# Moving the fetches of a gate's weight granules from SyncE's DMA queue to ScalarE's, in the main loop of a two-layer decoder step

## The chip, the cores and the metric

The kernel runs on one core of one Trainium2 chip. The metric is device time in microseconds, the median of three runs. Engines: PE (TensorE), ACT (ScalarE), DVE (VectorE), POOL (GpSimd) and SP (SyncE, which only issues DMAs here). SP and ACT each have a DMA queue of their own; until the change nearly all loads go out on SP's.

## The reference, cut to what matters

One inference step of a short-convolution layer and a sparse-attention layer, for 256 prompt tokens and 8 samples of 8 new tokens, all in float32. The part that the change touches is the second layer:

```
u  = rms_norm(x) @ w_qz                      # 2048 x (4*2048 + 48)
q  = rope(rms_norm(u[:, :2048]))
zg = silu(u[:, 2048:8192]) * sigmoid(u[:, 8192:])   # three gates, one for each branch
o3 = compressed, selected and window attention of q over the cached keys and values
x  = x + (o3 * zg).sum(branch) @ w_out
```

For each of the 8 samples, keys and values of 2048 cached positions come from pages of `cache_kv` (picked by a page table) and those of the 512 last positions from `state_win`.

## The kernel before

The program runs in stages: the convolution layer (up to about 550 us), its output product, the shared key/value projection, the query projection (to about 1070 us), the **main loop** (about 1070 to 1845 us), and the output product. The change is in the main loop alone.

The main loop has B = 8 steps. Step i does two things interleaved on PE. One is the attention of sample i (and of two prompt heads). The other is one slice of the three gate projections, three units of 256 output columns each. A gate unit is 8 granules of weights of 256 KB, so a step has 24; they are called z0 to z23 here (`use` in the code).

*The way of a granule.* A DMA brings it into one of two slots (`zslot`, ZS = 2). POOL splits it into a high and a low part (line 531 writes `w_hi`, line 525 `w_lo`), into one of HS = 4 buffers, when PE has used the granule four before. PE then multiplies it (`z_part`, 12 matmuls, line 598). The load of granule n may be issued when granule n-2 has been split:

```
sp.wait_ge(split_out, i * ZG + (G_Z + WS * GPS - ZS + use + 1))
```

*The way of keys and values.* They come in uses u0 to u19 of five slots (`vslot`, VS = 5), each of two DMAs of 256 KB; the load of use n waits until use n-5 is consumed (`v_used`). Keys come in five chunks c = 0 to 4 of two uses each (`KEY_USE`: u0 and u1, u2 and u3, u4 and u5, u8 and u9, u10 and u11); u6 and u7 are the window's values, u12 to u19 the selected values. For each chunk and each of four heads g, PE transposes keys into PSUM (`keys(c, g)`, line 602), ACT empties the transposed keys into SBUF (`empty_t`, line 313), and PE multiplies granule 4c+g. After the four heads PE does `scores(c)`, which needs all four emptyings. DVE adds the mask (line 1230). After `scores(4)` ACT takes exponentials (line 1553), granules z20 to z23 are multiplied among the prompt's scores, and the values are used (`pv`, u12 to u19): the tail of the step.

*SP's order.* SP issues in program order, and a wait holds everything behind it. Before the change, SP's list for a step has each half chunk of keys followed by two granules, and z20 to z23 before the first four value loads. Each page load first reads page numbers (line 435), then waits and issues two DMAs (line 440). The gates' small broadcast loads (line 447) are in this list too, each waiting for DVE to be done with the one before.

*ACT's order* in a step: empty `keys(0, 0)`; the exponentials of the compressed branch (line 1541); the other keys of chunk 0 and the first of chunk 1; the window's exponentials; and so on. It issues no DMA in the main loop before the change.

Of the kernel before, what the change touches and what calls it, by code (L numbers as in the profile page):

```python
# [31 lines left out]
P = 128  # L32
# [3 lines left out]
B, T = 8, 8  # L36
# [14 lines left out]
UNIT = 256  # L51
GATES = 3 * H

WS = 4
WSZ = KT // 4 * UNIT
GK = 2
GSZ = GK * UNIT
GPS = WSZ // GSZ
HS = 4
HALF = KT // 2 // GK  # L60
ZS = 2
# [10 lines left out]
class Chain:  # L72
# [14 lines left out]
    def leave(self, trips):  # L87
# [5 lines left out]
T_USES = ([("keys", c, g) for c in range(2) for g in range(G)] + [("probs_win", 0, 0)]  # L93
          + [("keys", c, g) for c in range(2, 5) for g in range(G)]
          + [("probs_sel", c, 0) for c in range(4)] + [("probs_new", 0, 0)]
          + [("prompt", c, 0) for c in range(3)] + [("prompt_cmp", 0, 0)])
# [9 lines left out]
def build(nc, ins, consts, outs, scratch):  # L106
# [5 lines left out]
    with ExitStack() as ctx:  # L112
        def sem(name):
            return ctx.enter_context(nc.semaphore(name))
# [45 lines left out]
        zslot = [kc(wring[:, s * GSZ:(s + 1) * GSZ]) for s in range(ZS)]  # L160
# [97 lines left out]
        hi_out, split_out, hn_raw, hn_hid = sem("hi_out"), sem("split_out"), sem("hn_raw"), sem("hn_hid")  # L258
        z_full = [sem(f"z_full{s}") for s in range(ZS)]
# [29 lines left out]
        G_Z = U_OUT * HALF  # L289
        ZG = 3 * KT // GK  # L290
        G_OUT = G_Z + B * ZG
        HDALL = H * HD

        def wload(sp, w, half, col, use, n):

            col = sp.snap(col)
            for q in range(2):
# [3 lines left out]
                sp.dma_start(slot[s], w[row:row + D // 4, bass.ds(col, UNIT)]  # L301
                             .rearrange("(k p) c -> p k c", p=P)).then_inc(w_full[s], 16)

        def empty_t(eng, copy, n, i):

            kind, c, g = T_USES[n]
            bank = 4 + n % 2
            if kind == "keys":
                eng.wait_ge(*((s_full, i * NSU + c) if c else (m_full, i * NMU + 1)))
            eng.wait_ge(t_full, i * NTU + n + 1)  # L310
            four = ps[:, bank, :].rearrange("p (a q) -> p a q", a=4)
            if kind == "keys":
                ins = copy(KTb[:, g, :], ps[:, bank, :])  # L313
            elif kind in ("probs_win", "probs_sel"):
                ins = copy(PT[c % 2], four)
            elif kind == "probs_new":
                ins = copy(PTn[0:NS, 0, :], ps[0:NS, bank, 0:P])
            elif kind == "prompt":
                ins = copy(Pp[:, :, c * P:(c + 1) * P], four)
            else:  # L320
                ins = copy(pcTp[0:PBK], ps[0:PBK, bank, :].rearrange("p (t q) -> p t q", t=2))
            ins.then_inc(t_free, 1)
# [24 lines left out]
        def _(sp):  # L347
# [61 lines left out]
                    wload(sp, w_qz[0], n % 2, i * (4 * UNIT) + n // 2 * UNIT, i * 8 + U_QUERY + n, n)  # L409
                window_copy(i + 6)  # L410

            def zload(i, use):
                u, kk, s = use // 8, use % 8, use % ZS
                col = sp.snap(i * UNIT + (1 + u) * HDALL)
                sp.wait_ge(split_out, i * ZG + (G_Z + WS * GPS - ZS + use + 1))
                sp.dma_start(zslot[s], w_qz[0, kk * GK * P:(kk + 1) * GK * P, bass.ds(col, UNIT)]  # L416
                             .rearrange("(k p) c -> p k c", p=P)).then_inc(z_full[s], 16)

            def vload(i, use, first, window, chunk, part, which):

                s = use % VS
                if first and s == 0:
                    sp.wait_ge(split_out, WS * GPS + G_Z)
                if first and s == 1:
                    sp.wait_ge(wg_out, 2)
                if first and s == VS - 1:
                    sp.wait_ge(x1_store, 16)
                    sp.wait_ge(hn_out, PIECES * NORM_B)
                srcs = []
                for k in range(2):  # L430
                    j = 4 * chunk + 2 * part + k
                    if window:
                        src = state_win[bass.ds(i, 1), j * P:(j + 1) * P, which].rearrange("o l g d -> (o l) (g d)")
                    else:
                        page = sp.value_load(ptab[0:1, bass.ds(i * NPG + j, 1)], min_val=0, max_val=cache_kv.shape[0] - 1)  # L435
                        src = cache_kv[bass.ds(page, 1), :, 2 + which].rearrange("o l g d -> (o l) (g d)")
                    srcs.append(src)
                sp.wait_ge(v_used, i * V_USES + use + 1)
                for k in range(2):
                    sp.dma_start(vslot[s][:, k, :], srcs[k]).then_inc(v_full[s], 16)  # L440

            def gload(i, u):

                row = sp.snap(i * 2 + u * H)
                if u or not isinstance(i, int):
                    sp.wait_ge(gb_used, i * 3 + u)
                sp.dma_start(gbc, gates_dram[bass.ds(row, 2), :].rearrange("(o h) t -> o h t", o=1)
                             .to_broadcast([P, 2, NT])).then_inc(gb_full, 16)

            def main_step(i, first):  # L450
                for c in range(CHUNKS):
                    for part in range(2):
                        vload(i, KEY_USE[c] + part, first, c == 0, max(c - 1, 0), part, 0)
                        zload(i, 4 * c + 2 * part)
                        zload(i, 4 * c + 2 * part + 1)
                    if c == 2:
                        for part in range(2):
                            vload(i, VWIN_USE + part, first, True, 0, part, 1)
                    if c == 2:
                        if first:  # L460
                            sp.wait_ge(gates_out, 16)
                        gload(i, 0)
                    if c == 3:
                        gload(i, 1)
                for n in range(8):
                    if n < 4:
                        zload(i, 20 + n)
                    if n == 4:
                        gload(i, 2)
                    vload(i, VSEL_USE + n, False, False, n // 2, n % 2, 1)  # L470


            main_step(0, True)
            with sp.Fori(1, B) as i:
                main_step(i, False)
# [884 lines left out]
        def _(act):  # L1360
            s = nc.scalar
# [152 lines left out]
            act.wait_ge(vts_out, 2)  # L1514


            with act.Fori(0, B) as i:
                st = lambda a, n=1: stat[:, a:a + n]

                def empty(lo, hi):  # L1520
                    for n in range(lo, hi):
                        if T_USES[n][0] == "probs_win":
                            act.wait_ge(rank_out, i + 1)
                        empty_t(act, s.copy, n, i)

                def exp_z(u):
                    act.wait_ge(w_used, i * ZG + (HS + G_Z + 8 * u + 8))
                    act.wait_ge(zu_free, i * 3 + u + 1)
                    s.activation(ezm, ps[:, 2 * (u % 2):2 * (u % 2) + 2, 0:NT], ACT.Exp, scale=-1.0).then_inc(ze_out, 1)

                def exp_prompt(qt, lo=0, hi=4):
                    act.wait_ge(pexp_in, i * 3 + qt + 1)
                    for a in range(lo, hi):
                        x = Sp[:, qt, a, 0:(qt + 1) * P]
                        ins = s.activation(x, x, ACT.Exp, bias=st(16 + 4 * qt + a), scale=SCALE, accum_out=st(24 + 4 * qt + a))
                    if hi == 4:
                        ins.then_inc(pexp_out, 1)

                empty(0, 1)
                act.wait_ge(cexp_in, i + 1)  # L1540
                s.activation(pcm, msb, ACT.Exp, bias=st(0), scale=SCALE, accum_out=st(1)).then_inc(cexp_out, 1)
                empty(1, 5)
                act.wait_ge(wexp_in, i + 1)
                s.activation(S[:, 0:WIN + NS], S[:, 0:WIN + NS], ACT.Exp, bias=st(3), scale=SCALE, accum_out=st(4)).then_inc(wexp_out, 1)
                empty(5, 9)
                exp_z(0)
                empty(9, 17)
                exp_z(1)
                empty(17, 21)
                act.wait_ge(sexp_in, i + 1)  # L1550
                for c in range(5):
                    x = S[:, SL + c * 512:min(SL + (c + 1) * 512, SN + NS)]
                    s.activation(x, x, ACT.Exp, bias=st(6), scale=SCALE, accum_out=st(SSUM + c)).then_inc(sexp_out, 1)
                empty(21, 22)
                exp_prompt(0)
                empty(22, 23)
                exp_prompt(1, 0, 2)
                empty(23, 24)
                exp_prompt(1, 2, 4)
                exp_z(2)  # L1560
                empty(24, 25)
                act.wait_ge(pexp_in, i * 3 + 3)
                s.activation(pcs, pcs, ACT.Exp, scale=SCALE).then_inc(pexp_out, 1)
                empty(25, NTU)


            act.wait_ge(m_free, B * NMU + 1)
# [72 lines left out]
```

## Time and profile before

| | |
|---|---|
| median of 3 runs | 2005.82 us (2004.71 to 2006.89) |
| the profiled execution: its own time | 2009.29 us |
| its span | 2007.5 us |
| busy in the span: PE, PE's weight loads, DVE, ACT, POOL | 91%, 84%, 41%, 32%, 58% |
| mean granted PE clock | 0.96 |
| HBM read over the span | 375.46 MB |

Busy shares are means over stages that have different limits. What the main loop waits for is read from its own stretch, in the rows below; times there are microseconds from the start of the span. A row of the timeline reads: start, duration, engine, line, operation, output <- input, shape, count, and in brackets the engine's idle time before it with what ended it.

### The profile page before, as it was taken

The numbers are of one execution on the slowest core, as the hardware profiler recorded it, in microseconds if no ns is written. First come the engines' busy times: TensorE is split into PE (matmuls) and PEld (weight loads), VectorE is DVE, ScalarE is ACT, GpSimd is POOL, SyncE is SP. The second block draws the span as 40 slices with busy tenths as digits, with TensorE's granted clock in tenths as the row PEclk, the third lists the DMA queues.
The fourth block names the chain that finished last, engine by engine and source line by source line (L and its number), as shares of the span: only waits on it lengthen the run. The fifth ranks groups of instructions, "written<-read, shape, count | busy, mean of one in ns | idle before, by whom it ended". The sixth has DMA issues, their size and how long they took to land.

```text
span 2007.5 us, 43723 instructions
## 1 busy us (share of the span) xinstructions
PE 1828.5 (91%) x15201; PEld 1695.2 (84%) x15201; DVE 823.7 (41%) x1115; ACT 638.2 (32%) x1189; POOL 1170.9 (58%) x1062
## 2 busy tenths in 40 slices
PE   5999999999999899998797988889798989887999
PEld 3999999999999899997796877787686778776999
DVE  4323332133231362353665554645554555456100
ACT  3333333333343343334332232323323232323000
POOL 1666666666667566663655545455464646463886
PEclk9999999999999999998998999999998989898999
DMA  8678888888734465564534667566666665664542
GB/s 229 200 252 259 264 257 262 259 262 264 253 129 153 123 235 182 172 195 144 161 105 132 187 192 200 178 192 208 187 196 190 196 185 180 181 195 126 192 135 72
DMA packets 274434, 385.57 MB, mean 192 GB/s; under 512 B 18711, under 2 KB 210604, under 8 KB 273836
## 3 DMA queue, kind: packets, MB, share of 16 engines
q1 hardware_dynamic: 269226, 375.53, 60.6%
q10 hardware_dynamic: 5156, 9.39, 1.3%
q8 instruction: 28, 0.46, 0.1%
q14 instruction: 24, 0.20, 0.0%
HBM read 375.46 MB, written 25.90 MB: 200 GB/s over the span
## 4 chain that ended last, share of the span: by engine, by line
POOL 30%; issue 26%; PE 24%; DMA 10%; DVE 5%; SPq 4%; POOLq 1%; ACT 1%; DVEq 0%; ACTq 0%
POOL w_lo L525 27%; PE ps L598 21%; DMA wring<-in_w_qz 8%; PE ps L602 3%; POOL w_hi L531 2%; SPq L440 2%; DVE big L1134 1%; SPq L435 1%; DMA big<-in_cache_kv 1%; POOLq L524 1%; DVE big L1138 1%; DMA wring<-in_w_out_b 1%; DVE big L1139 0%; DVE big L1345 0%; SPq L416 0%
## 5 line engine op out<-in xcount | busy, mean ns | idle before, releaser
L525 POOL TENSOR_TENSOR w_lo<-wring,w_hi 128x512 fp32r<-128x512 f32 x736 | 976.4, 1329 | 438.4 <-ACT w_hi L1375 416.2
L598 PE MATMUL ps<-hn_hi,w_hi 128*128 128x320 f32 (+1 forms) x2512 | 813.2, 324 | 32.4 <-DVE hn_lo L1027 22.2
L598 PE MATMUL ps<-hn_lo,w_hi 128*128 128x320 f32 (+1 forms) x2512 | 788.0, 314 | 0.0
L598 PE MATMUL ps<-hn_hi,w_lo 128*128 128x320 f32 (+1 forms) x2512 | 787.7, 314 | 0.0
L598 PEld LDWEIGHTS ps<-hn_hi,w_hi 128*128 128x128 f32 (+1 forms) x2512 | 481.9, 192 | 48.5 <-issue 31.8
L598 PEld LDWEIGHTS ps<-hn_lo,w_hi 128*128 128x128 f32 (+1 forms) x2512 | 482.2, 192 | 1.5 <-issue 0.6
L598 PEld LDWEIGHTS ps<-hn_hi,w_lo 128*128 128x128 f32 (+1 forms) x2512 | 481.2, 192 | 0.7
L1375 ACT CAST w_hi<-wring 128x512 fp32r<-128x512 f32 x480 | 295.5, 620 | 569.2 <-PE ps L598 565.5
L531 POOL TENSOR_SCALAR w_hi<-wring 128x512 fp32r<-128x512 f32 x256 | 170.2, 665 | 362.8 <-DMA wring<-in_w_qz 298.3
L598 PE MATMUL ps<-w_hi,hn_hi 128*128 128x256 f32 (+1 forms) x672 | 191.7, 285 | 6.9 <-DVE hn_lo L1027 6.8
L598 PE MATMUL ps<-w_lo,hn_hi 128*128 128x256 f32 (+1 forms) x672 | 189.8, 282 | 0.0
L598 PE MATMUL ps<-w_hi,hn_lo 128*128 128x256 f32 (+1 forms) x672 | 189.7, 282 | 0.0
L313 ACT COPY big<-ps 128x512 f32<-128x512 f32 x160 | 93.6, 585 | 280.7 <-PE ps L602 280.6
L598 PE MATMUL ps<-big 128*32 128x512 f32 (+7 forms) x1216 | 141.1, 397 | 26.0 <-DMA big<-in_cache_kv 17.3
L602 PE MATMUL ps<-ident,wring 128*128 128x128 f32 x608 | 110.1, 307 | 35.5 <-issue 35.0
L598 PEld LDWEIGHTS ps<-big 128*32 128x32 f32 (+3 forms) x1216 | 78.4, 142 | 64.3 <-issue 27.7
L602 PEld LDWEIGHTS ps<-ident,wring 128*128 128x128 f32 x608 | 83.3, 159 | 53.7 <-issue 50.5
L598 PEld LDWEIGHTS ps<-w_hi,hn_hi 128*128 128x128 f32 (+1 forms) x672 | 117.0, 174 | 9.3 <-issue 7.7
L598 PEld LDWEIGHTS ps<-w_lo,hn_hi 128*128 128x128 f32 (+1 forms) x672 | 116.5, 173 | 0.2
L598 PEld LDWEIGHTS ps<-w_hi,hn_lo 128*128 128x128 f32 (+1 forms) x672 | 116.6, 174 | 0.0
L602 PE MATMUL ps<-ident,big 128*128 128x128 f32 (+6 forms) x485 | 90.0, 300 | 13.4 <-DMA big<-in_x_sample 10.7
L1078 DVE TENSOR_TENSOR big<-big,ps 128x512 f32<-128x512 f32 x8 | 5.5, 688 | 232.5 <-PE ps L598 232.5
(152 smaller groups left out, 1486.4 us busy)
## 6 DMA issues: line engine op xcount, KB each, us to landing
wring<-in_w_in_a SPq DMA_DIRECT2D x128, 512.0 KB, 6.0
big<-in_cache_kv SPq DMA_DIRECT2D x128, 512.0 KB, 5.3
wring<-in_w_qz SPq DMA_DIRECT2D x192, 256.0 KB, 3.3
wring<-in_cache_kv SPq DMA_DIRECT2D x192, 256.0 KB, 3.8
wring<-in_w_kv SPq DMA_DIRECT2D x48, 512.0 KB, 3.6
wring<-in_w_out_a SPq DMA_DIRECT2D x32, 512.0 KB, 3.4
wring<-in_w_qz SPq DMA_DIRECT2D x32, 512.0 KB, 3.9
wring<-in_state_win SPq DMA_DIRECT2D x64, 256.0 KB, 4.3
```

The source lines that it names most:

```text
L313: ins = copy(KTb[:, g, :], ps[:, bank, :])
L435: page = sp.value_load(ptab[0:1, bass.ds(i * NPG + j, 1)], min_val=0, max_val=cache_kv.shape[0] - 1)
L440: sp.dma_start(vslot[s][:, k, :], srcs[k]).then_inc(v_full[s], 16)
L524: pool.wait_ge(hi_out, g + 1)
L525: nc.gpsimd.tensor_tensor(w_lo[:, h], raw, as_f32(w_hi[:, h]), ALU.subtract).then_inc(split_out, 1)
L531: nc.gpsimd.tensor_scalar(w_hi[:, h], raw, 1.0, 0.0, ALU.mult, ALU.add).then_inc(hi_out, 1)
L598: return nc.tensor.matmul(out, lhsT, rhs, start=start, stop=stop, **kw)
L602: return nc.tensor.transpose(out, in_, ident[0:n, 0:n])
L1078: v.tensor_tensor(cpad[:, :, 2:], csb[:, :, 0:NP], ps[:, 2:4, 0:NP], ALU.mult)
L1134: link(v.reciprocal(rs, rs))
L1138: v.tensor_tensor(sq[0:64], kn[64:128], two(sinT[64:128]), ALU.mult)
L1375: s.copy(w_hi[:, g % HS], slot[g // GPS % WS][:, g % GPS * GK:(g % GPS + 1) * GK, :]).then_inc(hi_out, 1)
```

## The change

`zload` takes the issuing engine as a parameter. In ACT's step, after the emptying of `keys(c, g)` and ahead of the next emptying, ACT waits for the slot and issues granule 4c+g+4; after that, between the emptyings of the selected probabilities, it issues the first four granules of the next step (`use` 24 to 27). SP keeps only z0 to z3 of the very first step. ACT's loop runs over seven steps, and the last step, which has no next one, is written out behind it. The arithmetic and the order on PE, DVE and POOL are the same.

```
+        def zload(eng, i, use):
+            u, kk, s = use % ZG // 8, use % 8, use % ZS
+            col = eng.snap(i * UNIT + (1 + u) * HDALL + use // ZG * UNIT)
+            eng.wait_ge(split_out, i * ZG + (G_Z + WS * GPS - ZS + use + 1))
+            eng.dma_start(zslot[s], w_qz[0, kk * GK * P:(kk + 1) * GK * P, bass.ds(col, UNIT)]
+                          .rearrange("(k p) c -> p k c", p=P)).then_inc(z_full[s], 16)
...
                     for part in range(2):
                         vload(i, KEY_USE[c] + part, first, c == 0, max(c - 1, 0), part, 0)
-                        zload(i, 4 * c + 2 * part)
-                        zload(i, 4 * c + 2 * part + 1)
+                        if first and c == 0:
+                            zload(sp, i, 2 * part)
+                            zload(sp, i, 2 * part + 1)
...
                 for n in range(8):
-                    if n < 4:
-                        zload(i, 20 + n)
...
                     for n in range(lo, hi):
+                        if n and T_USES[n - 1][0] == "keys":
+                            _, c, g = T_USES[n - 1]
+                            zload(act, i, 4 * c + g + HS)
                         if T_USES[n][0] == "probs_win":
...
                 empty(21, 22)
+                if more:
+                    zload(act, i, ZG)
                 exp_prompt(0)
                 empty(22, 23)
+                if more:
+                    zload(act, i, ZG + 1)
                 exp_prompt(1, 0, 2)
                 empty(23, 24)
+                if more:
+                    zload(act, i, ZG + 2)
                 exp_prompt(1, 2, 4)
                 exp_z(2)
                 empty(24, 25)
+                if more:
+                    zload(act, i, ZG + 3)
...
+            with act.Fori(0, B - 1) as i:
+                main_step(i, True)
+            main_step(B - 1, False)
```

SP in the loop before the change, between the second DMA of u10 and the load of u11. L416 are the granules z16 and z17, L435 the page numbers, L440 the keys:

```order
687 L440 DMA wring<-in_cache_kv 128x512
688 L415 REGISTER_ALU
689 L416 ISA [waits split_out]
690 L416 DMA wring<-in_w_qz 128x2x256
691 L415 REGISTER_ALU
692 L416 ISA [waits split_out]
693 L416 DMA wring<-in_w_qz 128x2x256
694 L435 ISA
695 L435 TENSOR_LOAD ptab
696 L435 ISA x3
```

The same place on SP after the change (L441 are the keys, L436 the page numbers):

```order
628 L441 DMA wring<-in_cache_kv 128x512
629 L436 ISA
630 L436 TENSOR_LOAD ptab
631 L436 ISA x3
632 L436 TENSOR_LOAD ptab
633 L436 ISA x2
634 L439 REGISTER_ALU
635 L441 ISA [waits v_used]
636 L441 DMA wring<-in_cache_kv 128x512
```

Both waits for a split are gone from between the two key loads, and u11 has only its own wait, for u6's slot.

ACT before the change, at the end of chunk 4: the emptyings of `keys(4, 2)` and `keys(4, 3)` (L313), the exponentials (L1553), and the emptying of the first selected probabilities (L315):

```order
468 L313 COPY big<-ps 128x512 [waits t_full]
469 L310 REGISTER_ALU [waits s_full]
470 L313 COPY big<-ps 128x512 [waits t_full]
471 L1553 ACTIVATE big<-big 128x512 [waits sexp_in]
472 L1553 ACTIVATE big<-big 128x512 x3
473 L1553 ACTIVATE big<-big 128x64
474 L310 REGISTER_ALU
475 L315 COPY big<-ps 128x512 [waits t_full]
```

The same place on ACT after the change, where L309 is first z22 and then z23, L321 the emptying of keys and L1556 the exponentials:

```order
520 L321 COPY big<-ps 128x512 [waits t_full]
521 L308 REGISTER_ALU
522 L309 ISA [waits split_out]
523 L309 DMA wring<-in_w_qz 128x2x256
524 L318 REGISTER_ALU [waits s_full]
525 L321 COPY big<-ps 128x512 [waits t_full]
526 L1556 ACTIVATE big<-big 128x512 [waits sexp_in]
527 L1556 ACTIVATE big<-big 128x512 x3
528 L1556 ACTIVATE big<-big 128x64
529 L308 REGISTER_ALU
530 L309 ISA [waits split_out]
531 L309 DMA wring<-in_w_qz 128x2x256
```

The wait for the slot of z22 now stands ahead of the emptying of `keys(4, 3)`, and z23 stands behind the exponentials' wait.

## Rows read from the trace of the kernel before

**Rows 1.** Windows: the third step of the main loop, each engine's busy time.

```profile
1279.00:1372.00 93.00, 81.57 (x694) 70.30 (x691) 48.62 (x77) 28.08 (x65) 49.37 (x55) 0.94 0.66 190
```

**Rows 2.** SP's waits, whole span: who for whom, us in total, times, longest.

```profile
SPq L416 <- POOL w_lo L525: 247.2, 133, 9.8
```

**Rows 3.** Timeline of SP in that step, around the last chunk's loads.

```profile
1319.88 0.87 SPq L440 DMA_DIRECT2D wring<-in_cache_kv  x2
1321.00 2.31 SPq L416 DMA_DIRECT2D wring<-in_w_qz  x2
1324.88 0.88 SPq L440 DMA_DIRECT2D wring<-in_cache_kv  x2
```

**Rows 4.** Timeline of PE at the same place.

```profile
1329.00 0.63 PE L602 MATMUL ps<-ident,wring 128*128 128x128 f32 x4 [3.07 <-issue]
1329.38 0.39 PE L598 MATMUL ps<-hn_hi,w_hi 128*128 128x320 f32 x1
...
1333.13 0.39 PE L598 MATMUL ps<-hn_hi,w_hi 128*128 128x320 f32 x1
...
1335.32 0.39 PE L598 MATMUL ps<-hn_hi,w_hi 128*128 128x320 f32 x1
```

**Rows 5.** Windows: PE's first 4 us after that wait (PEclk is third from the end).

```profile
1329.00:1333.10 4.10, 4.10 (x19) 4.06 (x20) 4.09 (x1) 0.58 (x1) 2.93 (x3) 0.58 0.43 124
```

**Rows 6.** PE's idle time before transposes (line 602), 1175 to 1845: us, times.

```profile
  issue: 31.9, 14
```

**Rows 7.** Page, DMA issues: KB each, median us to landing.

```profile
wring<-in_cache_kv SPq DMA_DIRECT2D x192, 256.0 KB, 3.8
```

**Rows 8.** Granule loads alone (line 416), 1175 to 1830.

```profile
DMA to landing us min/median/max: 2.6/3.3/6.9
```

**Rows 9.** Chain that ended last, at z23: start, us, what.

```profile
1342.06 5.92 DMA wring<-in_w_qz
...
1348.23 0.62 POOL w_hi L531
1348.93 1.28 POOL w_lo L525
1350.25 3.51 PE ps L598 x32
```

**Rows 10.** Timeline of ACT in that step: first exponentials, those after `scores(4)`.

```profile
1284.11 0.40 ACT L1541 ACTIVATE big<-big 128x128 f32<-128x128 f32 x1 [3.48 <-DVE big L1200]
...
1342.51 0.72 ACT L1553 ACTIVATE big<-big 128x512 f32<-128x512 f32 x1 [4.12 <-DVE big L1200]
...
1345.59 0.19 ACT L1553 ACTIVATION_READ_ACCUMULATOR big<-big 128x1 f32 x1
```

**Rows 11.** Line 310 on ACT's sequencer, 1342 to 1346.

```profile
L310 ACTq ALU_OP  x1: 35/35/35, 1342.5 to 1342.5; - x1
```

**Rows 12.** Timeline of SP: z22 in that step, and in the sixth.

```profile
1338.84 0.38 SPq L416 DMA_DIRECT2D wring<-in_w_qz  x1
...
1615.00 0.38 SPq L416 DMA_DIRECT2D wring<-in_w_qz  x1
```

**Rows 13.** Timeline of ACT: first exponentials of the sixth step.

```profile
1561.33 0.40 ACT L1541 ACTIVATE big<-big 128x128 f32<-128x128 f32 x1 [3.00 <-DVE big L1200]
```

**Rows 14.** Timeline of DVE: the mask added to `scores(4)`.

```profile
1340.62 0.69 DVE L1230 TENSOR_TENSOR big<-ps,big 128x512 f32<-128x512 f32 x1 [6.60 <-PE ps L598]
```

**Rows 15.** Line 1579: stores issued from ACT, ns min/median/max.

```profile
L1579 ACTq DMA_DIRECT2D out<-big x8: 373/378/444, 1873.5 to 2004.4; - x8
```

**Rows 16.** Timeline of ACT: the emptying of `keys(4, 3)`.

```profile
1337.80 0.59 ACT L313 COPY big<-ps 128x512 f32<-128x512 f32 x1 [1.61 <-PE ps L602]
```

**Rows 17.** The tail: SP's last value load, PE's wait for it, the stretch.

```profile
1358.39 0.86 SPq L440 DMA_DIRECT2D big<-in_cache_kv  x2
...
1363.42 1.66 PE L598 MATMUL ps<-big 128*32 128x128 f32 x24 [1.30 <-DMA big<-in_cache_kv]
...
1356.30:1363.40 7.10, 2.63 (x50) 1.52 (x49) 5.39 (x9) 3.12 (x11) 0.00 (x0) 0.79 0.86 233
```

More of the change, by code:

```diff
@@ L410, in _ @@
                 window_copy(i + 6)
[L412 to L417, printed above, removed]
             def vload(i, use, first, window, chunk, part, which):
@@ L1514, in _, with main_step @@
             act.wait_ge(vts_out, 2)
-            with act.Fori(0, B) as i:
+            def main_step(i, more):
                 st = lambda a, n=1: stat[:, a:a + n]
```

## The prediction

> **What bounds the kernel now.** I read the windows of one step of the main loop first. A step takes 93 us and PE is busy for 81.6 of them, at a mean granted clock of 0.94 [rows 1]. So PE is the bound, with about 11 us a step of waits and a few at half clock; only what shortens these can gain. Then SP's own waits: for 247.2 us of the main loop SP stood before a granule whose slot POOL had not yet freed [rows 2]. What stands behind it on SP are the loads of keys and values. The timelines show where PE pays for that. SP issued u10 at 1319.88, then z16 and z17 from 1321.00 to 1323.31, and u11 only at 1324.88 [rows 3]. A key load of two DMAs takes 3.8 us to land [rows 7], so u11 is there at about 1328.9, and PE, which needs both halves of chunk 4, stood 3.07 us and went on at 1329.00 [rows 4]. The 4.1 us after that wait ran at a mean clock of 0.58, mostly the lower level of 1.2 GHz, so z16 and its neighbours took 3.75 us to the next granule's start (1329.38 to 1333.13) against 2.19 for the one after [rows 4, 5]. That place costs 3.07 + 1.56 = 4.6 us. The last seven steps hold 31.9 us of such waits, 14 of them, two a step, for chunks 3 and 4 [rows 6]: 4.6 us a step, of which chunk 4 has about 3.2.
>
> **What the change removes from SP.** In the loop, 24 granule issues a step and their waits. u11's slot is that of u6, which PE frees right after `scores(2)`, more than 10 us before 1324.88, so u11 can be loaded well ahead: the wait of 3.2 us and its half clock of about 1.5 go, 4.7 us a step. Chunk 3's wait stays in part, since u9's slot is freed only by `keys(2, 3)`, just before PE needs u9; I count 0 to 1.4 there, and take 0.3. By PE alone the gain is thus up to 5.0 us a step.
>
> **What it adds: a new chain on ACT.** z4 can't be issued before ACT's first exponentials, since it stands behind their wait: 1284.11 in this step [rows 10]. From there z4, z6, ... z22 use the same slot, nine turns of landing, split and issue. z23 in the chain: landed at 1342.06 + 5.92 = 1347.98, low part done at 1348.93 + 1.28 = 1350.21, so a split is 2.23 us after landing, of which 1.90 are the two instructions [rows 9]; I take 2.3 for the turns that DVE slows, plus 0.17 from split to issue (as on SP). Landing is the unknown. It was 2.6 at least, 3.3 in the median, 6.9 at most [rows 8]. Alone a load is near 2.7. Behind two key DMAs in SP's one queue it was up to the 5.9 of z23. On a queue of its own it would share the DMA engines with a key load instead of waiting for all of it: about 1 us more than alone, for about half of the loads (the engines are busy 0.66 of the step [rows 1], a third of that with granules). I take 2.7 + 0.5 x 1.0 = 3.2; bounds 2.7 and 3.8, the landing of a key load itself [rows 7].
>
> The Trainium skill (DMA: Bandwidth & Descriptors, section Queues, rings and completion order) says that each DMA engine serves the queue rows that have work in turn, a packet at a time, and that SP and ACT each own one row. By that rule a granule would no longer wait for a whole key load, which is the low side of my range; no run here has yet shown two busy rows at once.
>
> Nine turns are 9 x (3.2 + 2.3 + 0.17) = 51.0 us, so z22 is issued at 1284.2 + 51.0 = 1335.2 where it was at 1338.84 [rows 12], 3.6 us sooner. In the sixth step the same sum gives 1561.4 + 51.0 = 1612.4 against 1615.00 [rows 12, 13], 2.6 sooner. z22 now counts in a new way: the emptying of `keys(4, 3)`, at 1337.80 before [rows 16], stands behind it on ACT, and `scores(4)` on PE needs it. After z22 come its issue (0.38, as ACT's stores take [rows 15]), the copy (0.59 [rows 16]) and the last quarter of the scores (1.06 / 4 = 0.26), with 0.17 for signals: DVE gets the scores 1.4 us later, at 1336.6 instead of 1340.62 [rows 14], 4.0 us sooner; in the sixth step, 2.9 or so by the same relation. I take 3.5 a step. This is under the 5.0 by PE alone, so ACT's wait for a slot takes back about 1.5 us of what SP gives. The same order holds at `scores(1)` and `scores(2)`, where I reckon 0.1 to 0.8 us, inside chunk 3's wait.
>
> **z23 and the exponentials.** z23 stands behind five exponentials that run from 1342.51 to 1345.78 [rows 10]. The sequencer does not wait for them: the register instruction behind them ran at 1342.5 [rows 11], as the first had just begun. So z23 goes out at about 2.0 us after DVE gets the scores, lands at 5.2 and is split at 7.5; PE got there at 9.6 (1350.25 - 1340.62 [rows 9, 14]), and without waiting would at about 8.7. I take nothing; the bound is 1.8 us later if the DMA did wait for the exponentials' end. The issue itself (0.38 each [rows 15]) lies beside ACT's copies, as ACT is busy for 28 of 93 us [rows 1]; without that cover it would be 9 us a step.
>
> **The tail.** z0 to z3 of the next step now load here. PE did not wait for them before, so their being early gains nothing. But SP's last value load, 1358.39, was waited for until 1363.42, and the DMA engines were 86% busy around it, at 233 GB/s [rows 17]. I expect two of the four granules to fall there: 512 KB at that rate are 2.2 us; between that and nothing I take 1.2, in the seven steps that have a next one. Less sits in this than a whole load since PE's other waits in the tail overlap it.
>
> **Sum.** -3.5 x 8 + 1.2 x 7 = -28.0 + 8.4 = -19.6 us. Against the profiled execution's 2009.29 us that is 1989.7; it is 3.5 us over the median, so for the median 2005.82 - 19.6 = **1986 us**.
>
> **Rivals.** *Slower: ACT's slot waits are dearer than SP's.* ACT now stands in a wait with the emptyings behind it, and PE's scores behind those. Each 0.1 us of landing costs 9 x 0.1 = 0.9 us a step once the slot's chain decides. Over the eight steps the net is 2.45 us a step (19.6 / 8), so from a mean landing of 3.2 + 2.45 / 9 = 3.47 us on the change loses. The median before was 3.3 with many near 2.7 and the z12 and z23 kind over 5 [rows 8, 9], and the mean of all must be above the median: that speaks for it. Against it, the long ones are those issued right behind a key load on the same queue. At 3.7 us it is 9 x 0.5 - 2.45 = 2.05 us a step slower: 2022 us.
>
> *Nothing happens.* PE's waits move from the key loads to ACT's emptyings and the sum is zero: some 2004 us. The Trainium skill (same page, section Issuing engines are not separate DMA queues) says that DMAs of all issuers run on the same 16 engines, and that several issuers only save the sequencer's issue time. By that rule the gain is SP's issue time where it was on the path, a few tenths a step. For this rival speaks that the bytes are the same and the engines two thirds busy [rows 1]; against it that SP's 247 us were waits, not issue time [rows 2].
>
> *The slot's chain is hidden.* With landings of 3.0 or less it keeps ahead of PE, and PE's own 5.0 us a step count; with little lost in the tail, 2005.8 - 40 = 1966 us.
>
> **Chances.** Forecast 0.50, slower rival 0.22, nothing 0.15, hidden chain 0.13. The forecast's own range, landings from 2.9 to 3.4 us and the tail from 0 to 2.2: 1968 to 1999. The range that should hold 8 in 10 reaches into the hidden chain and about half of the slower case: 1967 to 2012. 0.2% is 4 us, about what this measurement tells from no change: faster 0.63, same 0.15, slower 0.22.
>
> **What the profile after would show.** Right: SP's waits for POOL at granules are almost gone, and ACT has them instead; PE's wait before chunk 4's transposes is under 0.5 us and z16 runs at full clock; z22's issue to `scores(4)` is about 1.4 us; granules land in about 3.2 us. Wrong: granules land in more than 3.5 us on ACT's queue, PE waits for ACT before line 598's scores by 2 us or more in several chunks, or PE's last wait for values in the tail is longer by 2 us or more.

## The result: slower by 1.7%

The changed kernel takes 2040.66 us (median of 4 runs, 2033.18 to 2044.40); the kernel before, beside it on the same chip, 2005.74. The ratio is 1.0167, its 95% interval 1.0143 to 1.0190. The forecast was 1986 us; the slower rival (landings over 3.47 us) is the case that came. The profiled execution of the changed kernel took 2044.4 us with a span of 2042.6, 35.1 more than the 2007.5 of before, at the same clock of 0.96.

A step falls into a body, from PE's first product of z0 to that of z23, and a tail, from there to z0 of the next step. Windows of the third step's body and tail, first before, then after (length; busy time and count of PE, PEld, DVE, ACT, POOL; PEclk; DMA share; GB/s):

```profile
1278.98:1350.25 71.27, 64.42 (x497) 57.55 (x495) 35.66 (x53) 21.65 (x48) 44.38 (x48) 0.98 0.69 196
1350.25:1372.59 22.34, 17.77 (x201) 13.18 (x202) 13.56 (x24) 6.69 (x19) 5.58 (x9) 0.85 0.56 171
```

```profile
1290.41:1363.95 73.54, 68.00 (x497) 58.75 (x496) 32.61 (x52) 21.33 (x47) 41.28 (x46) 0.98 0.64 185
1363.95:1389.60 25.65, 18.31 (x205) 13.67 (x203) 14.55 (x26) 7.14 (x19) 8.05 (x11) 0.80 0.58 176
```

Over the last seven steps the bodies average 70.8 us before and 73.2 after, and the seven tails 22.7 and 24.7 (each from the first product of z0 and z23 in the timeline). That is 7 x 2.4 + 7 x 2.0 = 31 us; the first step's z23 is at 1166.15 after 1162.26, another 3.9 (its body is 7.3 us longer, 85.7 after 78.4, but its z0 came 3.4 sooner in this execution). Together 34.7 of the 35.1. So there are two losses, one in the chain of granules and one in the tail.

What the change was to remove is nearly gone. PE's idle time before transposes, line 602, 1191 to 1866 (us, times), answers to [rows 6], and the three starts of z16, z17 and z18 with the clock behind them to [rows 4, 5]:

```profile
  issue: 3.2, 4
```

```profile
1342.57 0.39 PE L598 MATMUL ps<-hn_hi,w_hi 128*128 128x320 f32 x1
...
1344.77 0.39 PE L598 MATMUL ps<-hn_hi,w_hi 128*128 128x320 f32 x1
...
1347.03 0.42 PE L598 MATMUL ps<-hn_hi,w_hi 128*128 128x320 f32 x1
```

```profile
1342.57:1346.67 4.10, 4.10 (x32) 4.09 (x31) 3.82 (x4) 0.58 (x1) 1.61 (x2) 1.00 0.91 245
```

31.9 us of waits became 3.2. z16 starts without a wait and z17 2.20 us later, at a clock of 1.00 where it was 0.58. That is 28.7 us gained, and the time still grew. The waits of SP, then of ACT and PE (us in total, times, longest), show where it went:

```profile
SPq L441 <- PE ps L602: 263.1, 40, 13.1
...
SPq L309 <- POOL w_lo L525: 7.9, 2, 6.3
```

```profile
ACT big L321 <- POOL w_lo L525: 194.8, 77, 5.9
...
PE ps L598 <- DMA wring<-in_cache_kv: 32.0, 13, 4.9
...
ACT big L323 <- POOL w_lo L525: 27.8, 7, 4.9
...
PE ps L598 <- ACT big L321: 24.5, 23, 4.2
```

SP's 247.2 us before granule slots [rows 2] are 7.9; its waits are now for PE to free key slots, the state it was meant to reach. ACT has the old wait instead: 194.8 + 27.8 = 222.6 us before emptyings, lines 321 and 323. And PE waits for those emptyings, 24.5 us in idle time. (Its 32.0 us before values, 17.5 in the kernel before, belong to the tail.) About as much again does not show as idle time. PE's groups by shape in the same body, before and then after (busy, mean ns of one, idle before):

```profile
L602 PE MATMUL ps<-ident,wring 128*128 128x128 f32 x63 | 10.6, 280 | 4.6 <-issue 4.6
L598 PE MATMUL ps<-big 128*32 128x512 f32 x40 | 5.3, 605 | 0.0
...
L598 PE MATMUL ps<-big,group 128*128 128x32 f32 x8 | 1.1, 279 | 1.7 <-DVE big L1204 1.7
```

```profile
L598 PE MATMUL ps<-hn_hi,w_hi 128*128 128x320 f32 x92 | 30.9, 336 | 2.3 <-POOL w_lo L525 2.3
...
L602 PE MATMUL ps<-ident,wring 128*128 128x128 f32 x63 | 10.6, 280 | 1.7 <-issue 1.7
L598 PE MATMUL ps<-big 128*32 128x512 f32 x40 | 8.7, 605 | 0.4 <-ACT big L321 0.4
L602 PE MATMUL ps<-ident,big 128*128 128x128 f32 x29 | 5.4, 285 | 1.1 <-ACT big L323 1.1
```

The 40 score products of five chunks take 605 ns each in both kernels, but the time in which at least one of them runs, their union, is 8.7 us after 5.3: those that ran side by side now start apart, as their keys are emptied apart. So 3.4 us of waiting stands there as busy time. With POOL's 2.3 and ACT's 1.5 this is 7.2 us in this step, more than the 2.9 gained at the transposes and the 1.7 at DVE. Over the last seven bodies the union of the scores grew from 5.3 to 9.2 us, PE's idle time fell from 6.1 to 5.7, and the rest of its busy time fell by 1.1, as the clock stood lower for less of a body (its mean was 0.95 to 0.98 before and 0.98 to 1.00 after): together the 2.4.

### The profile page after: what moved, and what is told of

It is laid out like the page before. It is cut to its first block, busy times and chain, and to the rows that moved or that the text cites. A ratio compares the mean times of both kernels' runs of the same rounds, so it can differ in the third digit from the quotient of the medians.

```text
span 2042.6 us, 43683 instructions
## 1 busy us (share of the span) xinstructions
PE 1854.9 (91%) x15201; PEld 1697.1 (83%) x15201; DVE 822.8 (40%) x1115; ACT 637.9 (31%) x1188; POOL 1171.0 (57%) x1062
## 4 chain that ended last, share of the span: by engine, by line
POOL 30%; issue 24%; PE 24%; DMA 14%; DVE 5%; ACT 1%; SPq 1%; POOLq 1%; ACTq 0%; DVEq 0%
POOL w_lo L525 28%; PE ps L598 21%; DMA wring<-in_w_qz 11%; PE ps L602 3%; DMA big<-in_cache_kv 2%; POOL w_hi L531 2%; DVE big L1134 1%; SPq L441 1%; POOLq L524 1%; DVE big L1138 1%; SPq L436 1%; DVE big L1139 0%; ACTq L309 0%; DVE big L1135 0%; DVE big L1345 0%
## 5 line engine op out<-in xcount | busy, mean ns | idle before, releaser
L598 PE MATMUL ps<-hn_hi,w_hi 128*128 128x320 f32 (+1 forms) x2512 | 810.1, 323 | 41.1 <-DVE hn_lo L1027 22.7
L598 PEld LDWEIGHTS ps<-hn_hi,w_hi 128*128 128x128 f32 (+1 forms) x2512 | 479.5, 191 | 59.3 <-issue 31.4
L598 PE MATMUL ps<-big 128*32 128x512 f32 (+7 forms) x1216 | 172.3, 400 | 44.8 <-ACT big L321 24.5
L321 ACT COPY big<-ps 128x512 f32<-128x512 f32 x160 | 93.9, 587 | 325.9 <-POOL w_lo L525 194.8
L598 PEld LDWEIGHTS ps<-big 128*32 128x32 f32 (+3 forms) x1216 | 83.7, 143 | 108.3 <-ACT big L321 48.9
L602 PE MATMUL ps<-ident,big 128*128 128x128 f32 (+6 forms) x485 | 91.9, 306 | 17.0 <-DMA big<-in_x_sample 10.4
L602 PEld LDWEIGHTS ps<-ident,wring 128*128 128x128 f32 x608 | 81.7, 157 | 23.1 <-issue 20.1
L1218 DVE RECIPROCAL big<-big 128x640 f32<-128x640 f32 x24 | 99.7, 4153 | 0.8
```

The costliest lines, as they stand in the source:

```text
L598: return nc.tensor.matmul(out, lhsT, rhs, start=start, stop=stop, **kw)
L602: return nc.tensor.transpose(out, in_, ident[0:n, 0:n])
L1218: link(v.reciprocal(ezm, ezm))
```

## The experiments

Times are medians; each ratio is to the kernel before on the same chip, with its interval. "Before" there took 2002.74 us for the first four runs, 2004.05 for the next four and 2004.86 for the last two. Bodies and tails are means over the last seven steps' bodies and the seven tails.

**1. z0 to z3 back on SP.** The changed kernel, where every step's first four granules go out from SP as before.

```diff
-                        if first and c == 0:
+                        if c == 0:
                             zload(sp, i, 2 * part)
                             zload(sp, i, 2 * part + 1)
...
-                if more:
-                    zload(act, i, ZG)
```

(The other three of these pairs go too.)

> The changed kernel with z0 to z3 of each step back on SP at their old place; ACT issues z4 to z23 only. Theory A (two parts: about 20 us in the body of the steps from the slot's chain on longer landings, about 14 us in the seven tails, where z0 to z3 of the next step share the DMA engines with the last value loads): the tail from z23 to the next z0 falls from 24.7 to about 22.7 us and the time to about 2026 us. Rival (all is in the body, the tail is longer only because the body leaves PE later): time stays at 2035 to 2041 us.

2049.65 us, 1.0216 (1.0188 to 1.0244). The tail is back at 23.0, but the body is 76.4 instead of 73.2. The early loads cost 1.7 us a step in the tail and save 3.2 in the body. So they are not what makes the change slow, and neither expectation came: z4 to z23 alone, moved, cost 5.6 us a step in the body.

**2. Only z0 to z3 on ACT.** The kernel before, with nothing but the next step's first four granules moved to ACT; z4 to z23 stay with SP.

```diff
-                        zload(i, 4 * c + 2 * part)
-                        zload(i, 4 * c + 2 * part + 1)
+                        if first or c:
+                            zload(sp, i, 4 * c + 2 * part)
+                            zload(sp, i, 4 * c + 2 * part + 1)
...
+                if more:
+                    zload(act, i, ZG)
```

(The other three of these pairs stay too.)

> The kernel before with only z0 to z3 of the next step moved to ACT; SP keeps z4 to z23. Theory A: the tails get about 2 us longer each, 2016 to 2020 us. Rival (an early start of the slot's chain is a gain and the tail is free): 2000 us or less.

2006.04 us, 1.0007 (0.9990 to 1.0023): no change, between the two that were expected. Body 68.9, 1.9 less than before; tail 24.9, 2.2 more. The tail's loss comes with these four alone; what the body loses in the changed kernel comes with z4 to z23.

**3. SP keeps the waits, without the loads.** In the changed kernel SP waits for each granule's slot at its old place, so that key loads go out as spread as before.

```diff
+                        elif c:
+                            for q in range(2):
+                                sp.wait_ge(split_out, i * ZG + (G_Z + WS * GPS - ZS + 4 * c + 2 * part + q + 1))
+                                sp.sem_inc(wait_carrier, 1)
```

(The same wait, for z20 to z23, stands ahead of each of the first four value loads.)

> The changed kernel, but SP still waits for the granules' slots at their old places, without loading anything there, so key and value loads keep their old times. If the granules land late because SP now sends its key loads early and close together: mean landing falls from 4.0 to 3.7 us or less and the time to 2015 to 2030 us, though the wait before chunk 4 comes back. If the second queue itself makes them late (a granule gets the smaller share beside a key load): landing stays at 4 us or more and the time goes up, 2045 to 2065 us.

2018.24 us, 1.0076 (1.0049 to 1.0103): giving SP its waits back takes some 20 us off the changed kernel (22 by the medians, 18 by the ratios). Body 70.0, tail 24.7. Here is its fourth step's body by PE's groups, the scores alone:

```profile
L605 PE MATMUL ps<-big 128*32 128x512 f32 x40 | 8.1, 619 | 3.4 <-ACT big L321 3.4
```

Scores still wait for emptyings, but the mean of z6 and z7's landing fell from 4.7 to 2.8 us and that from z4's issue to z22's from 57.8 to 54.6. So loading keys early, which the change does, lengthens the landings of the granules that meet them: over z4, z6, ... z20 the mean fell from 3.84 to 3.59. The mean landing of all 24 hardly fell (3.95 after 4.00), less than I expected: other granules now meet the keys, z11 and z12 (5.1 and 5.9), and PE stood idle before neither.

**4. Three slots, granules on ACT.** The changed kernel with a third granule slot, put over two tables that are dead when the loop begins.

```diff
-ZS = 2
+ZS = 3
...
-        cosT, sinT = sb("cosT", NT), sb("sinT", NT)
+        trig = sb("trig", 2 * NT)
+        cosT, sinT = trig[:, 0:NT], trig[:, NT:2 * NT]
...
-        zslot = [kc(wring[:, s * GSZ:(s + 1) * GSZ]) for s in range(ZS)]
+        zslot = [kc(wring[:, s * GSZ:(s + 1) * GSZ]) for s in range(2)] + [kc(trig[:, 0:GSZ])]
```

(In the very first step SP also waits until these tables are dead, as shown in run 5.)

> The changed kernel with three granule slots in place of two (the third in the rotary tables' space, free by then). Theory A's first part (the chain of a slot decides): a turn of 6.4 us now covers three granules, ACT's waits for POOL fall from 220 us to under 60, PE's waits for ACT's emptyings too, and the time falls to 1995 to 2015 us, the tails' 14 us remaining. Rival (ACT's own order or the shared DMA engines decide, not the slot): 2030 us or more.

1974.56 us, 0.9848 (0.9818 to 0.9878): faster than both kernels, and than was expected. Windows of the fifth step's body and tail:

```profile
1455.42:1519.12 63.70, 62.25 (x497) 56.04 (x496) 33.63 (x52) 20.62 (x44) 43.13 (x47) 1.00 0.71 214
1519.12:1544.09 24.97, 18.13 (x205) 13.50 (x203) 14.55 (x26) 7.74 (x23) 7.68 (x9) 0.79 0.56 161
```

PE's idle time in a body is down to 1.5 us, and ACT's 222.6 us before emptyings to 10.4. The tail keeps its loss. With landings no shorter (4.17 in the mean), one more slot takes the chain off PE's path.

**5. Three slots, granules on SP.** The same third slot in the kernel before: the control for run 4.

```diff
-ZS = 2
+ZS = 3
...
+                        if first and c == 0 and part == 1:
+                            sp.wait_ge(rope_out, 15)
                         zload(i, 4 * c + 2 * part)
```

(The tables are joined as in run 4.)

> The kernel before with three granule slots instead of two, all granules still from SP. If the two-slot chain is what makes ACT's queue lose, then the gain of the move with three slots is the difference of this run to the three-slot kernel on ACT (1974.6 us against 2002.7 for before on its chip, a ratio of 0.985). Theory (slots and queue both count): SP's wait for POOL falls well under 247 us but not to zero, and the time is between, 1982 to 1996 us, a ratio of 0.990 to 0.997. Rival 1 (the third slot alone does it, the queue is worth nothing): 1970 to 1980 us. Rival 2 (the third slot is worth nothing without the move): 2000 to 2006 us.

1961.13 us, 0.9787 (0.9760 to 0.9814), the fastest of all, under even rival 1's range: the third slot does it, the queue does not. Windows of the fourth step, SP's wait for granule slots, and PE's idle time before transposes (line 605 here, 1185 to 1768):

```profile
1359.13:1422.27 63.14, 62.03 (x497) 55.98 (x496) 33.74 (x52) 21.22 (x47) 44.24 (x48) 1.00 0.71 217
1422.27:1444.79 22.52, 17.64 (x204) 13.22 (x203) 14.17 (x26) 7.04 (x19) 6.18 (x7) 0.85 0.55 173
```

```profile
SPq L417 <- POOL w_lo L528: 137.0, 70, 4.5
```

```profile
  issue: 8.3, 10
```

SP still waits 137.0 us before granules, and keys come in time all the same: the waits at transposes fell from 31.9 to 8.3. The body is 63.9 against 64.2 with the granules on ACT, the tail 22.6 against 24.5. With slots enough, the move is worth nothing in the body, and costs 7 x 1.9 = 13 us in the tails, as much as the two medians differ.

**6. Three slots on ACT, z0 to z3 on SP.** Run 4 with run 1's edit.

> The three-slot kernel on ACT, with the next step's first four granules back on SP. Theory (those four cost the tail about 1.7 us a step beside the last value loads, and with three slots the body no longer needs them early): tail 23 us instead of 24.5, body about 64 as before, so 1960 to 1968 us. Rival (their early loading is worth as much in the body as with two slots, 3 us a step): 1980 to 1990 us.

1980.92 us, 0.9893 (0.9867 to 0.9919): the rival. The tail falls to 23.1, 1.4 less than in run 4, and the body rises to 66.2, 2.0 more or 14 in seven steps. PE starts each of z4 to z7 right behind its split in two to five of the eight steps, which is 3.4 us of idle time. In run 5, where SP issues them ahead of ACT's first exponentials, it does in none. Another 3.3 us are waits for DVE, of which run 4 has none, and its waits at transposes are 2.7 longer than run 4's; the rest stays open.

**7. Three slots on ACT, SP keeps the waits.** Run 4 with run 3's edit.

> The three-slot kernel on ACT, with SP keeping the waits for granule slots (without the loads) at their old places, so that key loads go out as spread as before. Theory (with three slots the chain has slack, so a granule's longer landing beside bunched key loads costs nothing): no gain, and some loss since keys come later, 1972 to 1990 us. Rival (bunched key loads cost as much as they did with two slots, 22 us): 1952 to 1960 us.

1979.95 us, 0.9881 (0.9857 to 0.9905), body 64.3, tail 24.4. The 20 us of run 3 are not there: with slack in the chain, early key loads cost nothing that shows. Whether it is a little slower than run 4 the intervals don't tell.

**8. Half granules, from ACT.** The changed kernel, fetching one of the two 128-row pieces of each granule.

```diff
-            eng.dma_start(zslot[s], w_qz[0, kk * GK * P:(kk + 1) * GK * P, bass.ds(col, UNIT)]
+            eng.dma_start(zslot[s][:, 0:GK // 2], w_qz[0, kk * GK * P:(kk * GK + GK // 2) * P, bass.ds(col, UNIT)]
```

> The changed kernel with only the first of the two rows of 128 partitions of each granule fetched (256 KB less 128 KB; the other half of the slot keeps what it held, so the gates' product is computed from stale weights). Everything else stands: slots, waits, splits, order on ACT. Theory (the price of a turn is the landing): mean landing falls from 4.0 to about 3.0 us, nine turns give 9 us a step, of which PE's own work leaves at most the 9 us between the bodies of 73.2 and 64.2 us, so 1975 to 1990 us. Rival (ACT's order, a wait with the emptyings behind it, costs whatever the landing is): 2025 to 2040 us.

1985.81 us, 0.9910 (0.9891 to 0.9928). The mean landing is 3.15 us, the body 67.5 and the tail 23.1. Only what a granule fetches changed, and some 50 us of the changed kernel's time went (55 by the medians, 51 by the ratios), while ACT's waits for slots keep their places in its order. So ACT's order by itself does not cost 35 us. That the price is the landings does not follow from this run alone, since shorter landings may help the kernel before as well; run 10 looks at that.

**9. Half granules for the next step's first four alone**, from ACT.

```diff
+            rows = GK // 2 if use >= ZG else GK
-            eng.dma_start(zslot[s], w_qz[0, kk * GK * P:(kk + 1) * GK * P, bass.ds(col, UNIT)]
+            eng.dma_start(zslot[s][:, 0:rows], w_qz[0, kk * GK * P:(kk * GK + rows) * P, bass.ds(col, UNIT)]
```

> The changed kernel with half of each granule fetched for the next step's first four alone (the other half of the slot keeps what it held, so a part of the gates comes from stale weights). Theory (the tail grew by 2.0 us a step because these four granules share the DMA engines with the last value loads): tail from 24.7 to 23.3 us, body as after, 73.2, so about 10 us under the changed kernel, 2028 to 2033 us. Rival (it is ACT's order: the issues and their slot waits stand ahead of the emptyings in the tail): tail stays at 24.5 or more, 2038 to 2043 us.

2030.80 us, 1.0138 (1.0103 to 1.0173); the ratio's interval still overlaps that of the changed kernel, but in the profile the seven tails average 23.0 after 24.7, the bodies 73.8 after 73.2. So most of the tail's loss is those granules' bytes beside the last value loads, not ACT's order.

**10. Half granules, from SP.** The kernel before with run 8's edit.

> The kernel before (granules from SP) with half of each granule fetched (the other half of the slot is stale). The changed kernel with half granules, whose landings were 3.15 us in the mean, took 1985.8 us, a ratio of 0.991. Theory of the prediction (below a landing of 3.47 us the move gains 9 us a step for each us, so about 3 us a step here): this kernel is slower than that, 2005 to 2015 us less what the shorter landings give SP, so 1995 to 2010 us. Rival (getting the granules off SP is worth nothing at any landing, since what holds PE is the two slots' chain, and the tail is dearer): 1965 to 1985 us.

1975.99 us, 0.9870 (0.9837 to 0.9903): the rival. Windows of the fourth step, of run 8 and then of this one:

```profile
1367.49:1436.32 68.83, 65.45 (x498) 56.43 (x496) 33.47 (x52) 21.33 (x47) 43.41 (x48) 1.00 0.55 160
1436.32:1458.97 22.65, 18.28 (x205) 13.69 (x203) 14.17 (x26) 7.04 (x19) 7.81 (x9) 0.85 0.52 157
```

```profile
1360.22:1426.30 66.08, 62.35 (x498) 56.00 (x496) 35.06 (x53) 21.76 (x48) 43.57 (x47) 1.00 0.57 169
1426.30:1448.48 22.18, 17.88 (x201) 13.38 (x202) 13.58 (x24) 6.39 (x19) 6.57 (x10) 0.85 0.48 154
```

Half granules take 29 us off the kernel before and some 50 off the changed one: 4.5 and 5.7 a step in the bodies, 0.3 and 1.6 in the tails. So shorter landings shrink the loss of the move from 35 us to some 10, but don't turn it into a gain, even at a mean of 3 us: bodies 66.3 on SP and 67.5 on ACT, tails 22.4 and 23.1.

## Why the prediction was wrong, step by step

**"What the change removes from SP"** was right in its place and nearly in its size: 28.7 us at the transposes, 4.1 a step, and the half clock behind chunk 4's wait gone. (The lower clock went from the bodies only in part: 4.9 us of it a step before, 2.4 after, worked out from each body's mean clock and its two levels.) What it missed is that the wait needed two things, the shared queue and only two slots: run 5 removes three quarters of it with every granule still on SP.

**"What it adds: a new chain on ACT"** is the step that failed, by its landing term: 3.2 us forecast, bounds 2.7 and 3.8, and 3.84 measured. The form of the sum held. ACT's start of the chain and its first turns, and z22 in front of the last emptying of keys (start, duration, what; then the landings at line 309 in the last seven steps, which answer to [rows 8]):

```profile
1294.21 0.40 ACT L1544 ACTIVATE big<-big 128x128 f32<-128x128 f32 x1 [2.16 <-DVE big L1200]
1294.43 0.38 ACTq L309 DMA_DIRECT2D wring<-in_w_qz  x1
...
1300.04 0.38 ACTq L309 DMA_DIRECT2D wring<-in_w_qz  x1
1300.53 0.59 ACT L321 COPY big<-ps 128x512 f32<-128x512 f32 x1 [3.08 <-POOL w_lo L525]
...
1352.50 0.38 ACTq L309 DMA_DIRECT2D wring<-in_w_qz  x1
1352.99 0.58 ACT L321 COPY big<-ps 128x512 f32<-128x512 f32 x1 [1.34 <-POOL w_lo L525]
```

```profile
DMA to landing us min/median/max: 2.6/3.4/7.8
```

z4 goes out behind the first exponentials, z6 at 1300.04 is 0.16 us behind the split it waited for, and no turn up to z22 at 1352.50 is further behind: nine turns in 58.1 us, 57.8 in the mean of seven steps, forecast 51.0. Over the chain's z4, z6, ... z20 the landing is 3.84 us in the mean (forecast 3.2) and the split's end 2.45 behind it (forecast 2.3): 9 x (0.64 + 0.15) = 7.1 us, which is the miss of 6.8. The chain began a little earlier than I had it, 4.0 us behind PE's z0 against 5.1 in [rows 10]'s step (1284.11 behind 1278.98). So the body went from -3.5 to +2.4.

Seen against before, the chain is no shorter at all. On SP z4 went out at 0.9 us behind z0 in the mean and the nine turns took 58.4; on ACT it is 4.0 and 57.8. Turn by turn, the issue went out 0.14 us behind the split after 0.62, and that gain was spent on the landing, 3.84 after 3.51, and on the split, 2.45 after 2.36. The 3.1 us at the start, which run 8 has again against run 10 (4.0 and 0.3), were in my sum only through the end point, so I took the two-slot chain for something that the change adds. It was there before: with two slots and whole granules in the chain the body ends in the mean 11.0 to 11.5 us behind z22's issue, wherever the granules come from (z22 at 59.3 us behind z0 before, 61.8 after, 65.3, 57.9, 58.5 and 62.5 in runs 1, 2, 3 and 9). SP's 247 us before slots [rows 2] were waits in this chain and in its twin on the other slot.

The landing estimate, 1 us more than alone for half the loads, took a queue of its own for a shield. It had put z23's 5.92 us down to two key DMAs ahead of it in SP's queue; the trace of before has two value DMAs ahead of z23 there, and two more, issued 1.7 us or more behind it, in flight with it. Sorted by how many key, value or window DMAs were in flight with a granule for 0.8 us or more, granules with none or one landed in 2.8 us in both kernels. With four it was 4.5 before (41 granules) and 5.1 after (32), but 4.4 from ACT in run 3 (30), where the keys go out as spread as before; so the queue alone does not make it longer. Examples from the changed kernel are z7 of the third step, issued at 1301.99 beside key and window loads, and z11 and z12, issued at 1317.89 and 1319.83 with only the last 0.6 us of a key load beside the first:

```profile
DMA to landing us min/median/max: 6.1/6.1/6.1
```

```profile
DMA to landing us min/median/max: 2.7/2.7/2.7
```

The Trainium skill (DMA: Bandwidth & Descriptors, section Queues, rings and completion order) has each DMA engine serve its busy queue rows in turn, which I read as the low side of the range. With two queues busy the landings were not shorter: 4.00 us in the mean after 3.67, and with three slots 4.17 on ACT against 4.18 on SP. No run here shows a gain from a second row. The other rule of the Trainium skill that I weighed (same page, section Issuing engines are not separate DMA queues) is that DMAs of all issuers share the same 16 engines and that several issuers save only the time to issue. The bodies of runs 4 and 5, 64.2 and 63.9, agree with it.

**"z23 and the exponentials"** was right. z23 was issued at 1358.34, 0.16 us behind its split, amid five exponentials that ran from 1356.61 on; ACT's sequencer did not wait for them.

**"The tail"** was too cheap, though inside its bounds of 0 and 2.2: 2.0 us a step, 14 in all, for my 1.2 and 8.4. Of the 2.0, 1.5 are idle time of PE and 0.5 are busy time, at a mean clock of 0.79 to 0.86 in the tails after 0.85. The two granules that fall beside the last value loads were issued at 1369.78 and 1370.73 and took 6.3 and 7.8 us to land. PE's timeline in that tail, and its longest wait at the same place before:

```profile
1371.09 0.65 PE L598 MATMUL ps<-wring,big 128*32 128x128 f32 x16 [1.07 <-ACT big L323]
1372.99 0.64 PE L598 MATMUL ps<-wring,big 128*32 128x128 f32 x16 [1.26 <-DMA wring<-in_cache_kv]
...
1377.48 1.08 PE L598 MATMUL ps<-wring,big 128*32 128x128 f32 x16 [3.62 <-DMA wring<-in_cache_kv]
```

```profile
1361.04 1.08 PE L598 MATMUL ps<-wring,big 128*32 128x128 f32 x16 [1.58 <-DMA wring<-in_cache_kv]
```

So 1.58 us became 3.62. The first step was taken like the others; its z4 went out 13.8 us behind PE's z0, where SP had issued it 1.0 ahead, and its body grew by 7.3 us.

**The rivals.** "Slower" named the mechanism and the point: above 3.47 us the change loses. At 3.84 its rule gives 9 x 0.37 x 8 = 26.6 us, the split term 9 x 0.15 x 8 = 10.8 more, the tail 14 - 8.4 = 5.6: 43 us, for the 35 measured. I gave it 0.22 although the median before was 3.3 with a mean that had to be higher; the mean was 3.67, and 3.51 over the chain's own z4, z6, ... z20, so averaging would have put the forecast on the other side, if only just. Its point of 3.47 is not confirmed as a place where the move turns into a gain: run 8, at 3.15, still has the longer body and tail than run 10. "Hidden chain" came with a third slot: run 4 at 4.17 had a body of 64.2, run 8 at 3.15 one of 67.5. No run had a mean landing of 3.0 or less from ACT.

Open is how the DMA engines share time between the two queues; no run set issue times alike on one queue and on two. Issuing from POOL right behind the split, without any wait on ACT or SP, wasn't tried.

## What to carry to other kernels

A wait of a load for its slot belongs to the ring of slots, not to the queue: the next turn comes a landing, a release and an issue after the last, and moving the wait to another engine hands it to whatever is queued there. Before moving a load, work out turns x (mean landing + release + issue) against the time that the consumer needs, and add a slot if the chain is the longer: here one more slot of 256 KB gave 2.1% where the move lost 1.7%. And loads that are freed to go early share the engines with those on the critical chain.

## What had not been expected of the hardware

A second queue, otherwise idle, gave a granule no shorter landing beside other loads: with four of them in flight 5.1 us in the changed kernel and 4.4 in run 3, against 4.5 on the shared queue. And waiting can hide in busy time: in the third step PE's 40 score products kept their 605 ns each while their union grew from 5.3 to 8.7 us.
